# Seven products for eight in half of one FFN of a two-layer SSM trunk

### Which function is being tuned?

```python
def _rmsnorm(x, g):
    y = x * lax.rsqrt(jnp.mean(x * x, axis=-1, keepdims=True) + EPS) * g
def _ffn_half(x, g, w_gu, w_down):          # w_gu (1024, 8192), w_down (4096, 1024)
    h = _rmsnorm(x, g)
    gate, up = jnp.split(h @ w_gu, 2, axis=-1)
    return (jax.nn.silu(gate) * up) @ w_down
# in the S5 mixer
    ga, gb = jnp.split(g @ w_glu, 2, axis=-1)
    return ga * jax.nn.sigmoid(gb), new_re, new_im
```

### What was edited?

In chunks 1 to 7 of f = 1, h = 1, the two column pieces of 408 are the two columns of the 2x2 form; the third piece keeps its gate and up group. The 28 units (chunk, j) have seven products of four matmuls for 32 matmuls of 408 columns. The sums of activations are made once, in slots of chunk 0; the down groups get a new order. rstd of norm (3, 0) stays in PSUM and its slots move to chunks 1 to 3; the S5 state operations move into the down stages of chunks 2 to 6. The GLU product is written over its PSUM bank and not over the SBUF tile. The scratch for DMA descriptors goes from 4096 to 8192.

```diff
+HALF = [(1, c, 1) for c in range(1, 8)]
+HUNITS = [(f, c, h, j) for f, c, h in HALF for j in range(4)]
+HP = 408
+NPS = (3, 4, 16)
+HDOWN = ([(0, 2), (1, 2), (2, 2), (3, 2), (0, 0), (1, 0), (0, 1), (1, 1), (2, 0), (2, 1), (3, 0), (3, 1)]
+         + [(m, n) for m in range(4, KT) for n in range(3)])
...
-        if (f, c, h) == (1, 3, 1):
-            return ("states", None, u)
-        if (f, h) == (1, 1) and c < 2:
-            return ("slow", (3, 0), c * 12 + u)
+        if (f, c, h) == (1, 0, 1):
+            return ("hts", None, u)
+        if (f, h) == (1, 1) and c in (1, 2, 3):
+            return ("nps", (3, 0), (c - 1) * 12 + u)
...
+    def pool_hsums(self, w):
...
+        if w >= NSUM:
+            G.wait_ge(self.pe_grp, self.done("hP3", w - NSUM))
...
+        G.tensor_tensor(s[:, 0], a[:, 2], a[:, 3], ALU.add).then_inc(self.p_hs, 1)
+        G.tensor_tensor(s[:, 2], a[:, 0], a[:, 2], ALU.subtract).then_inc(self.p_hs, 1)
+        G.wait_ge(self.p_hs, 4 * w + 1)
+        G.tensor_tensor(s[:, 1], s[:, 0], a[:, 0], ALU.subtract).then_inc(self.p_hs, 1)
+        G.wait_ge(self.p_hs, 4 * w + 3)
+        G.tensor_tensor(s[:, 3], a[:, 1], s[:, 1], ALU.subtract).then_inc(self.p_hs, 1)
...
+    def pe_ffn_half(self, f, c, h):
...
+            self.pe_hproduct(w, "P1")
+            T.wait_ge(self.p_hs, 4 * w + 4)
...
+            self.pe_hproduct(w, "P6")
+            self.pe_acc(self.g[("gate", f, c, h, j, 2)], wv[:, 0], h, 2, half=True)
+            self.pe_hproduct(w, "P2")
+            self.pe_hproduct(w, "P7")
+            self.pe_hproduct(w, "P5")
+            self.pe_acc(self.g[("up", f, c, h, j, 2)], wv[:, 1], h, 2, half=True)
+            self.pe_hproduct(w, "P4")
+            self.pe_hproduct(w, "P3")
+            for n in range(3):
+                self.pe_slot(*self.slot_of(f, c, h, j * 3 + n))
...
+    def pe_hproduct(self, w, nm):
...
+        lhs, rhs = {"P1": (a[:, 0], x[:, 0:4, 0:HP]), "P2": (a[:, 1], x[:, 4:8, 0:HP]),
+                    "P3": (s[:, 3], x[:, 4:8, HP:2 * HP]), "P4": (a[:, 3], t[:, 3]), "P5": (s[:, 0], t[:, 0]),
+                    "P6": (s[:, 1], t[:, 1]), "P7": (s[:, 2], t[:, 2])}[nm]
...
+    def act_half(self, w):
...
+        A.activation(self.ht1[i][:], self.bank(self.g[("hP1", w)])[:, 0:HP], AF.Copy).then_inc(self.a_hw, 1)
+        if HUNITS[w][3] > 0:
+            self.act_half2(w - 1)
+        self.act_silu(*HUNITS[w], 2)
...
+        A.activation(self.hsg[i][:], self.bank(self.g[("hP2", w)])[:, 0:HP], AF.Silu).then_inc(self.a_hw, 1)
...
+    def act_nps(self, arg, n):
...
+        A.activation(v, v, AF.Ln, bias=EPS, scale=1.0 / D).then_inc(self.a_ln, 1)
+        A.wait_ge(self.a_ln, 3 * self.ni[arg] + n + 1)
+        A.activation(v, v, AF.Exp, scale=-0.5).then_inc(self.a_rs, 1)
...
+    def dve_ffn_half(self, f, c, h):
...
+            V.tensor_tensor(u2, b6, t1, ALU.add).then_inc(self.d_hw, 1)
+            if j > 0:
+                self.dve_half2(w - 1)
+            self.dve_slot(*self.slot_of(f, c, h, j * 3))
...
+            V.tensor_tensor(u3, b6, t1, ALU.add).then_inc(self.d_hw, 1)
...
+            V.tensor_tensor(u3, b5, u3, ALU.add).then_inc(self.d_hw, 1)
+            self.dve_hid(f, c, h, j, 2)
+            self.dve_slot(*self.slot_of(f, c, h, j * 3 + 1))
...
+            V.tensor_tensor(b6, b6, t1, ALU.add).then_inc(self.d_hw, 1)
...
+            V.tensor_tensor(self.hid[:, j, 0:HP], b6, sg, ALU.mult).then_inc(self.d_hw, 1)
...
+            V.tensor_tensor(b5, b5, u2, ALU.add).then_inc(self.d_hw, 1)
+            self.dve_slot(*self.slot_of(f, c, h, j * 3 + 2))
+        for i, (m, n) in enumerate(HDOWN):
+            if i == 2:
+                self.dve_half2(w)
+            if i == 14 and 2 <= c < 7:
+                self.dve_states(c - 2)
+            self.dve_add(f, c, h, m, n)
...
-                V.scalar_tensor_tensor(tm, tm, 1.0, self.bank(self.g[("ga", h, j, n)])[:, 0:nsz],
-                                       ALU.add, ALU.mult).then_inc(self.d_ga, 1)
+                ga = self.bank(self.g[("ga", h, j, n)])[:, 0:nsz]
+                V.scalar_tensor_tensor(ga, tm, 1.0, ga, ALU.add, ALU.mult).then_inc(self.d_ga, 1)
```

More of the change, by code:

```diff
@@ L68, in __init__ @@
     def __init__(self):
-        nc = bass.Bass("TRN2", target_bir_lowering=False, dynamic_dma_scratch_size=4096)
+        nc = bass.Bass("TRN2", target_bir_lowering=False, dynamic_dma_scratch_size=8192)
         self.nc = nc
@@ L227, in _sbuf @@
         o[0] = off
+        self.hT = place("sb_hT", [128, 4, 4, HP], F16)
+        self.hsums, self.ht1, self.hu2, self.hu3, self.hsg = [], [], [], [], []
+        for i in range(NSUM):
+            self.hsums.append(place("sb_hsum%d" % i, [128, 4, 4, 128], F16))
+        for i in range(2):
+            self.ht1.append(place("sb_ht1_%d" % i, [128, HP], F32))
+            self.hu2.append(place("sb_hu2_%d" % i, [128, HP], F32))
+            self.hu3.append(place("sb_hu3_%d" % i, [128, HP], F32))
+            self.hsg.append(place("sb_hsg_%d" % i, [128, HP], F32))
+        assert o[0] <= end, (o, end)
+        o[0] = off
         self.lastsq = place("sb_lastsq", [128, 2, KT, 408], F32R)
@@ L275, in _sems @@
         self.d_T = s("d_T")
+        self.p_hs = s("p_hs")
+        self.a_hw = s("a_hw")
+        self.d_hw = s("d_hw")
+        self.d_hT = s("d_hT")
         self.a_c = s("a_c")
@@ L313, in _number @@
         self.nbank = 0
+        self.ring = list(range(MAINB))
         self.xc = {}
@@ L331, in group @@
             if b is None:
-                b = self.nbank % MAINB
+                b = self.ring[self.nbank % MAINB]
                 self.nbank += 1
@@ L364, in ffn @@
                 return ffn_last(base)
+            if (f, c, h) in HALF:
+                return ffn_half(f, c, h, base)
             for j in range(4):
@@ L383, in ffn, with hproduct, hopen, ffn_half @@
                     adds((1, 3, 4, 6)[f], h, m, self.piece[("dn", f, c, h, 0)] + (3 if f == 3 else 0))
+        def hproduct(w, nm, need, b):
+            self.g[("h" + nm, w)] = len(self.gneed)
+            self.gneed.append([need] if need else [])
+            self.gbank.append(b)
+        def hopen():
+            b = self.ring[self.nbank % MAINB]
+            self.nbank += 1
+            return b, self.bank_last.get(b)
+        def ffn_half(f, c, h, base):
+            for j in range(4):
+                w = HUNITS.index((f, c, h, j))
+                piece(("gu", f, c, h, j), base + j)
+                u = self.tu[("hid", f, c, h, j, 2)] = len(self.tu)
+                A, need = hopen()
+                hproduct(w, "P1", need, A)
+                B, need = hopen()
+                hproduct(w, "P6", need, B)
+                group(("gate", f, c, h, j, 2), self.a_t, u + 1)
+                hproduct(w, "P2", (self.a_hw, self.haw[(w, "T1")]), A)
+                hproduct(w, "P7", (self.d_hw, self.hdw[(w, "U2")]), B)
+                C, need = hopen()
+                hproduct(w, "P5", need, C)
+                group(("up", f, c, h, j, 2), self.d_t, u + 1)
+                hproduct(w, "P4", (self.d_hw, self.hdw[(w, "U3")]), B)
+                hproduct(w, "P3", (self.d_hw, self.hdw[(w, "C22")]), C)
+                self.bank_last[A] = (self.a_hw, self.haw[(w, "C11")])
+                self.bank_last[B] = (self.d_hw, self.hdw[(w, "H1")])
+                self.bank_last[C] = (self.d_hw, self.hdw[(w, "H2")])
+                ends(("gu", f, c, h, j))
+            for i in range(2):
+                piece(("dn", f, c, h, i), base + 4 + i)
+            self.xlast.update(self.xnew)
+            ring = [self.ring[(self.nbank + i) % MAINB] for i in range(MAINB)]
+            early = [b for b in ring if b not in (B, C)] + [B]
+            self.ring = [C] + early[3:] + early[:3]
+            self.nbank = 0
+            for i, (m, n) in enumerate(HDOWN):
+                group(("down", f, c, h, m, n), self.d_x, add(f, c, h, m, n), early[i % 5] if i < 8 else None)
+            for i in range(2):
+                ends(("dn", f, c, h, i))
+            if c == 7:
+                for m in range(1, KT):
+                    adds((1, 3, 4, 6)[f], h, m, self.piece[("dn", f, c, h, 0)])
         def product(w, nm, need, b):
@@ L446, in series @@
                         w += 1
+            self.ring = [(self.banks(w)[0] + i) % MAINB for i in range(MAINB)]
+            self.nbank = 0
         def ffn_last(base):
@@ L468, in glu @@
                     u = self.tu[("glu", h, j, n)] = len(self.tu)
-                    group(("ga", h, j, n), self.d_ga, (h * KT + j) * 3 + n + 1)
+                    group(("ga", h, j, n), self.d_t, u + 1)
                     group(("gb", h, j, n), self.a_t, u + 1)
@@ L504, in conv @@
                 adds(5, h, m, self.piece[("zo", h, m // 2)] + 1)
+        self.hdw, self.haw = {}, {}
+        for w, (f, c, h, j) in enumerate(HUNITS):
+            self.hdw[(w, "U2")] = len(self.hdw) + 1
+            if j > 0:
+                self.hdw[(w - 1, "H2")] = len(self.hdw) + 1
```

(215 more changed lines are left out.)

### What did one profiled run look like?

One profiled execution on the slowest core, in us unless ns is written; L12 is line 12 of the kernel. 1 busy time (PEld: TensorE's weight loads), 2 busy tenths in 40 slices (PEclk: granted clock), 3 DMA queues, 4 the chain that ended last, 5 costly groups with the idle time before them and its releaser, 6 DMA issues.

```text
span 3211.6 us, 64440 instructions; the slowest of 8 cores (3209.3 to 3211.6 us)
## 1 busy us (share of the span) xinstructions
PE 3180.7 (99%) x21068; PEld 2021.4 (63%) x21068; DVE 2248.2 (70%) x4795; ACT 800.2 (25%) x1508; POOL 648.9 (20%) x651
## 2 busy tenths in 40 slices
PE   8999999999999999999999999999999999999998
PEld 6666666666666666666666666666566666666665
DVE  7777677765677755553368888885767578888865
ACT  4222322223222234111122222221311212222216
POOL 0001300002200014000023222222321222222214
PEclk9999999999999999999999999999999999999999
DMA  8855687765587643444442222222443432222235
GB/s 182 158 96 94 119 153 128 121 103 101 94 148 128 111 82 61 79 75 79 73 71 49 40 41 41 41 41 47 73 78 68 75 60 37 40 39 39 37 57 145
DMA packets 186672, 265.25 MB, mean 83 GB/s; under 512 B 96368, under 2 KB 132848, under 8 KB 186352
## 3 DMA queue, kind: packets, MB, share of 16 engines
q0 software_dynamic: 52272, 189.32, 37.0%
q1 hardware_dynamic: 132448, 69.58, 8.6%
q10 hardware_dynamic: 1632, 2.23, 0.3%
HBM read 422.42 MB, written 30.06 MB: 141 GB/s over the span
## 4 chain that ended last, share of the span: by engine, by line
PE 94%; POOL 2%; DVE 1%; issue 1%; DMA 1%; ACT 1%; SPq 0%; DVEq 0%; ACTq 0%; POOLq 0%
PE ps L979 44%; PE ps L1038 19%; PE ps L1147 16%; PE ps L1057 11%; PE ps L1292 2%; POOL sb_rstd L877 2%; DVE sb_xnh L1706 1%; DMA sb_x<-xT 1%; PE ps L1236 0%; PE ps L1112 0%; PE ps L1249 0%; PE ps L1213 0%; PE ps L967 0%; DVE sb_x L1744 0%; POOL sb_ssum L877 0%
## 5 line engine op out<-in xcount | busy, mean ns | idle before, releaser
L979 PE MATMUL ps<-sb_xnh,sb_wh 128*128 128x408 f16 x7632 | 1196.8, 317 | 0.6 <-ACT sb_tmp L1479 0.6
L979 PEld LDWEIGHTS ps<-sb_xnh,sb_wh 128*128 128x128 f16 x7632 | 740.8, 98 | 424.5 <-issue 4.5
L1734 DVE TENSOR_TENSOR sb_hid<-ps,sb_tmp 128x408 bf16<-128x408 f32 (+1 forms) x480 | 255.1, 534 | 581.2 <-PE ps L979 447.0
L1147 PE MATMUL ps<-sb_hid,sb_wbf 128*128 128x408 bf16 (+1 forms) x3744 | 583.0, 317 | 5.6 <-DVE sb_x L1744 5.4
L1479 ACT ACTIVATE sb_tmp<-ps 128x408 f32<-128x408 f32 (+1 forms) x480 | 223.9, 473 | 1211.2 <-PE ps L979 1199.6
L1744 DVE SCALAR_TENSOR_TENSOR sb_x<-ps,sb_x 128x408 f32<-128x408 f32 (+1 forms) x960 | 471.2, 531 | 69.9 <-PE ps L1147 40.6
L1147 PEld LDWEIGHTS ps<-sb_hid,sb_wbf 128*128 128x128 bf16 x3744 | 365.2, 98 | 217.0 <-issue 10.0
L834 POOL DMA_DIRECT2D sb_wh<-wpc x207 | 112.5, 544 | 1860.5 <-PE ps L979 841.4
L1057 PE MATMUL ps<-sb_hidj,sb_wbf 128*128 128x364 bf16 (+1 forms) x2304 | 356.2, 317 | 1.1 <-DVE sb_x L1832 1.1
L1832 DVE SCALAR_TENSOR_TENSOR sb_x<-ps,sb_x 128x364 f32<-128x364 f32 (+1 forms) x576 | 304.2, 535 | 44.2 <-DVE sb_x L1832 4.8
L1038 PE MATMUL ps<-sb_T,sb_sum 128*128 128x364 f16 (+1 forms) x1728 | 312.5, 317 | 0.0
(11 more groups left out here) (214 smaller groups left out, 2625.0 us busy)
## 6 DMA issues: line engine op xcount, KB each, us to landing
sb_wh<-wpc POOLq DMA_DIRECT2D x207, 512.0 KB, 6.9
sb_wbf<-wpc POOLq DMA_DIRECT2D x150, 512.0 KB, 8.4
sb_cs<-w_cs SPq DMA_DIRECT2D x20, 408.0 KB, 6.4
sb_x<-xT SPq DMA_DIRECT2D x8, 544.0 KB, 16.5
w_xs<-sb_xn SPq DMA_DIRECT2D x16, 272.0 KB, 6.4
sb_U<-w_xs SPq DMA_DIRECT2D x128, 34.0 KB, 3.8
sb_xn<-w_ys SPq DMA_DIRECT2D x128, 34.0 KB, 6.3
yT<-sb_x SPq DMA_DIRECT2D x8, 544.0 KB, 2.7
```

What stands on the lines that cost most here:

```text
L979: mm = T.matmul(self.bank(g)[:, 0:nsz], w[:, k, :], xn[:, h, k, n0:n0 + nsz], start=(k == 0), stop=(k == KT - 1))
L1147: mm = T.matmul(self.bank(g)[:, 0:nsz], wv[kk // 2][:, kk % 2, m * 128:(m + 1) * 128], self.hid[:, kk, n0:n0 + nsz], start=(kk == 0), stop ...
L1734: V.tensor_tensor(self.hid[:, j, n0:n0 + nsz], self.bank(self.g[("up", f, c, h, j, n)])[:, 0:nsz], self.tmp[u % 4][:, 0:nsz], ALU.mult).th ...
```

### How fast was the old version?

| | before |
|---|---|
| median of 3 runs | 3212.43 us |
| profiled execution, its own time | 3212.63 us |
| its span, slowest core (core 3) | 3211.6 us |
| TensorE busy | 3180.7 us (99%) |
| VectorE busy | 2248.2 us (70%) |
| ScalarE busy | 800.2 us (25%) |
| GpSimd busy | 648.9 us (20%) |
| granted TensorE clock, 8 cores | 0.999 to 1.0 |

### What was predicted before the run?

TensorE, busy 45.00 of 45.00 us, was taken to bound the changed stage. The terms summed as 3212.4 - 19.2 + 3 + 1 - 1 = 3196 us; the prediction was 3196.5 us, range 3193 to 3202.

### What happened to the run time?

Run time stayed within half a per cent, down by 0.48%.

The changed kernel took 3196.97 us (median of 5 runs, 3196.67 to 3197.3) against 3212.43 us: ratio 0.9952, 95% interval 0.9937 to 0.9967, so 15.5 us less.

A forecast was written before the change was run, and what follows sets the result against it.

The forecast's parts named there:

- Matmuls left out: In the 28 changed units, 112 matmuls of 408 columns at 0.171 us each go, all on the path: 19.2 us less.
- ScalarE's bursts for rstd: Logarithm, exponential and table loads between units delay P1's copy, so TensorE stalls 2 + 1 us over two bursts.
- VectorE "just fits": VectorE's eight operations per unit take 4.5 us, 6.3 us in eight units with the norm's multiplies; no time added.
- Later squares for the next norm: The next norm's squares come later because of the new down order: about 1 us added.
- Some of today's small waits go: Some small waits of the kernel before vanish: 1 us less in the sum.
- GpSimd's sums: Four weight sums per unit, 4 x 1.18 = 4.7 us plus an issue, fit in the 7.3 us available.
- the way to a slower kernel that had been feared: Weight sums miss their slack; 28 units wait at P6, 0.8 us or more each: about 3219 us; slower 0.03.
- the rival: Follow-up's rival: down order, moved work give part of the gain; matmuls put back, 3212 us or less; no chance given.

### Why was the prediction right, and where a term missed?

The kernel went from 3212.43 to 3197.0 us; 3196.5 us had been forecast, with a range of 3193 to 3202. The main cause is the 112 matmuls of 408 columns that are no longer issued in a stage where TensorE is busy without a pause. Shown twice: a chunk without a norm burst fell from 44.24 to 41.48 us, 2.76 us in each of 7 chunks; and with four matmuls per unit put back, and all the new work of the other engines kept, the chunk took 44.24 us again and the kernel 3214.6 us.

The account on core 3, from the down group ahead of chunk 0 to the end of chunk 7: before 1252.65 to 1619.74 us, 367.09 us; after 1251.60 to 1602.84, 351.24 us; 15.85 us less. Term by term:

- **Matmuls left out, forecast -19.2 us.** Measured 7 x 2.76 = -19.3 us. Four matmuls of 408 columns start 0.69 us apart from the next four, so one costs 0.1725 us; eight of 272 columns take 0.93 us, 0.116 each, at granted clock 1.00, the 2.4 GHz level. The forecast had 0.171 us, 1% low, from a window's count of 295 matmuls, and a window also counts those that lie across its edges (291 where a chunk has 288). The Trainium skill, page "TensorE: Matmul & The Clock Gate", section "Back-to-back issue gap", gives the gap as N/2.4 + 2.5 ns for a single matmul, 172.5 ns for 408 columns by an estimate from it; the trace agrees. The same section says that in a stream of weight loads and matmuls this formula is too high at large N (131 ns measured at 512 columns); here, with a weight load for every matmul, the stream kept to 172.5 ns at 408 columns, and the measurement decides.
- **ScalarE's bursts for rstd, forecast +3 us.** The mechanism was the one named: ScalarE's copy of P1, the first of a unit's seven products, stands behind the norm's logarithm and exponential and their table load, and TensorE cannot add the product P2 onto P1's bank before that copy. With logarithm and exponential turned into plain copies, which need no load, the kernel fell by 3.3 us and TensorE's waits of 2.7 us in the stage by 2.5. The Trainium skill, page "ScalarE: Activation LUTs", section "Table sets: the hidden batching unit", says that copy is in every set and that the logarithm and the exponential share one; the trace agrees, with a load ahead of the first logarithm, none between the two, none for the copy of P1, and one for the next silu.
- **VectorE "just fits", forecast 0 us.** This step missed, by 1.0 us. Three multiplies of the norm in each of eight units leave a backlog that the down stages of chunks 1 and 2 pay with 0.37 and 0.44 us. The forecast compared sums, 6.3 us of work in a unit of 6.6, and left no room for gaps: in the last unit of chunk 1 VectorE is busy for 5.98 of 6.76 us, and the rest is waits of 0.16 to 0.28 us each, for a matmul group or for a result of its own. The late copies of P1 are not the reason: the down stages stayed as long when the table loads were taken out (15.29 and 15.36 us as recorded, for 14.91 elsewhere). Spread one to a unit, the multiplies let every down stage run at full rate and the stage fell by 1.0 us.
- **Later squares for the next norm, forecast +1 us.** Measured: a wait of 0.85 us for GpSimd's sum where there was none. The first square starts 5.1 us into the last down stage where it started 4.2 us into it before, and GpSimd's chain of adds follows it, 0.9 us later against the end of the stage (1595.43 to 1602.84 us, and 1611.43 to 1619.74 before). That the new down order, which finishes the first feature tiles later, is the reason is read from this trace; no run put the order back.
- **"Some of today's small waits go", forecast -1 us.** About right in size. The two waits of 1.06 us on x in the down stages around the norms stayed. What went was a wait of 0.84 us for GpSimd's sum in chunk 0, as the norm that asked for it moved to later chunks.
- **GpSimd's sums, forecast to fit.** They did: each sum took 1.14 to 1.17 us for the 1.18 forecast, a set is done at about 1449.4 us and its first product starts at 1450.84, a slack of 1.4 us, and no matmul waited for it. So the way to a slower kernel that had been feared, 0.8 us at every unit, did not open.

The chunks' account closes: 7 x 2.76 less the 3.11, 1.90 and 0.14 us by which chunks 1, 2 and 5 are longer, plus 1.68 us by which chunk 0 became shorter, is 15.85 us. Of the 1.68 us, 0.84 are the wait that went; the rest is the norm's own matmuls, which now stand in chunks 1 and 2. The new wait behind the stage leaves 15.0 us; the medians differ by 15.5. The other half microsecond I do not assign: the same work ahead of the stage ended 1.5 us apart between runs. The forecast's terms add up to 16.2 us less, so they miss this account by 1.2 us, of which VectorE's backlog is 1.0. That the forecast lay only 0.5 us from the median is luck in part: it was set 0.3 us above its own sum of 3196.2, and the half microsecond without an explanation went the same way. The main term is not luck.

That part of the gain came from the down order, the moved work or the GLU form was the rival. With the matmuls put back and all the rest kept, the kernel took over 2 us more than before, not less, and with the GLU form and the scratch size undone the time did not move (3197.0 us).

### What carries over to other kernels?

Where one engine is busy 100% of a stage, price the stage by that engine's instruction stream alone, and spend the other engines' idle time on cutting it; here 11 us more of VectorE's work and 18 us more of GpSimd's in a chunk cost nothing in the chunks without norm work (41.48 us, TensorE busy throughout). Then look for the places where another engine's work must finish between two neighbouring instructions of the full one: a ScalarE operation on which the full engine's next instruction waits should not stand behind a table load; here the loads of two bursts cost 3.3 us. When an added load is said to "just fit", check it in the chunks where it shares a unit with other bursts, and spread it over all that there are.

### What did the runs show of the hardware?

A VectorE operation with both inputs in SBUF can be held for as long as a GpSimd operation lasts. The second operation of the GLU product, groups by form, with the product in SBUF:

```profile
L2351 DVE SCALAR_TENSOR_TENSOR sb_x<-sb_tmp,sb_x 128x272 f32<-128x272 f32 x16 | 32.1, 2007 | 1.7
L2351 DVE SCALAR_TENSOR_TENSOR sb_x<-sb_tmp,sb_x 128x408 f32<-128x408 f32 x32 | 18.7, 583 | 3.3
```

and with the product in PSUM:

```profile
L2351 DVE SCALAR_TENSOR_TENSOR sb_x<-ps,sb_x 128x408 f32<-128x408 f32 x32 | 18.7, 583 | 3.3
...
L2351 DVE SCALAR_TENSOR_TENSOR sb_x<-ps,sb_x 128x272 f32<-128x272 f32 x16 | 7.1, 442 | 1.7
```

The smaller form has a mean of 2007 ns in SBUF and 442 in PSUM, 25 us of VectorE's time in all. The larger form takes 583 ns in both. The timeline of before, where the same operation is L2047, shows with what it collides:

```profile
1189.54 2.50 POOL L877 TENSOR_TENSOR sb_rstd<-sb_rstd,sb_sq 128x1088 f32<-128x1088 f32 x1
1189.59 2.76 DVE L2047 SCALAR_TENSOR_TENSOR sb_x<-sb_tmp,sb_x 128x272 f32<-128x272 f32 x1
```

VectorE's operation starts 0.05 us after GpSimd's and ends 0.3 us after it. The Trainium skill, page "SBUF — State Buffer", section "Who interferes with whom", says that a VectorE instruction with two SBUF inputs contends with a GpSimd instruction that reads SBUF; the trace agrees. Here VectorE was not the limit, so the kernel's time did not change. It fits with this that the new weight sums ran evenly: in the new units VectorE always has one operand in PSUM, and a sum never took over 1171 ns, where single ones of the older sums took up to 2244 ns.

A change of table cost ScalarE little more than the load: the copy starts at 1324.41 for 0.51 us, the load at 1324.93 for 1.28 us, and the silu at 1326.23. The silu begins 1.82 us after the copy's start, and 0.39 us after it where no load was needed, so the change costs 1.43 us.
